# Chunk systems of an RWKV-7 group: 64x64 blocks in quadrants of TensorE, the inverse and its transpose both kept by products

## What was changed

- The two chunks of a tile are stacked on partitions 0 to 63 and 64 to 127, so that a head's system is 128x64 and not 128x128. Each product becomes two 64x64 matmuls, one in each diagonal quadrant of TensorE; the pair products and AH go over all four quadrants. U, X, Y, Ak, XT, Rb, Rk and their masks have half the width.
- The transpose of the inverse is no longer made by transposing X and copying it on ScalarE. It starts from the masked U plus identity, and each level adds the product with operands changed about (Y, XT) to it, on VectorE.
- On GpSimd a wait for the second chunk's state stands ahead of the third step of the sample state.
- The bonus products (bo) come before the pair products; the fold of the adaLN part 11 and its turning lie among the pair products of tile 0.
- Y2 and AH are signalled for each chunk; the two stores of the wkv state have a semaphore of their own.
- Ahead of the experts the gathered rows are copied (x_copy) before the gate weights and the counts; on ScalarE the squares of the sample rows stand behind the branch for overflowing experts and not ahead of it.

The core of the diff:

```diff
         fslot = [view(4096 * s, DC, 512) for s in range(FR)]
         inv = Region(0, 12288)
-        U, X, Y, Ak, XT = (inv.take(8, 128) for _ in range(5))
-        Rb, Rk = inv.take(16, 128), inv.take(16, 128)
+        U, X, Y, Ak, XT = (inv.take(8, CH) for _ in range(5))
+        Rb, Rk = inv.take(16, CH), inv.take(16, CH)
+        inv.at = 9216
...
             pool.wait_ge(sem("sample_red"), 2)
             step(pool.tensor_tensor(Sv, Sv, vec(2), ALU.mult))
             step(pool.tensor_tensor(Tv, vec(4), red.unsqueeze(2).to_broadcast(sh), ALU.mult))
+            pool.wait_ge(sem("state_done"), 2)
             step(pool.tensor_tensor(Sv, Sv, Tv, ALU.subtract))
             step(pool.tensor_tensor(Tv, vec(1), vrow, ALU.mult))
...
-                                       bank("U", t, g)[:, :], ACT.Copy), "U", t, g)
-
-            def xt_copies(t):
-                for l in range(LEVELS - 1):
-                    for g in range(2):
-                        wait_full(act, "XT", t, g, l)
-                        out(act.activation(XT[:, 4 * g:4 * g + 4, :].rearrange("p u n -> p (u n)"),
-                                           bank("XT", t, g, l)[:, :], ACT.Copy), "XT", t, g, l)
+                                       bank("U", t, g)[:, 0:256], ACT.Copy), "U", t, g)
...
             for r in range(4):
                 block_step(E - 4 + r, last=(r == 3))
 
-            act.activation(small[0:1, 40:41], eps1[0:1, :], ACT.Sqrt)
-            act.wait_ge(sem("ys_added"), 2 * E)
-            for k in range(2):
-                r = slice(64 * k, 64 * k + NB)
-                act.activation(fsq[r, 4, :], y_s[r, :], ACT.Square, accum_out=sss[r, :])\
-                   .then_inc(sem("samples_squared"), 1)
             n = act.alloc_register("act_block")
             c = act.alloc_register("act_over")
             act.reg_mov(n, E)
...
+            act.activation(small[0:1, 40:41], eps1[0:1, :], ACT.Sqrt)
+            act.wait_ge(sem("ys_added"), 2 * E)
+            for k in range(2):
+                r = slice(64 * k, 64 * k + NB)
+                act.activation(fsq[r, 4, :], y_s[r, :], ACT.Square, accum_out=sss[r, :])\
+                   .then_inc(sem("samples_squared"), 1)
             for t in range(2):
...
-            four = lambda m: m.unsqueeze(1).to_broadcast([P, 4, 128])
-            grp = lambda b: b[:, :].rearrange("p (u n) -> p u n", u=4)
+            four = lambda m: m.unsqueeze(1).to_broadcast([P, 4, CH])
+            eight = lambda m: m.unsqueeze(1).to_broadcast([P, 8, CH])
+            grp = lambda b: b[:, 0:4 * CH].rearrange("p (u n) -> p u n", u=4)
...
+            def half_mask(k, t, g, dst, n0, m):
+                wait_full(dve, k, t, g)
+                out(dve.tensor_tensor(dst[:, n0 + 4 * g:n0 + 4 * g + 4, :], grp(bank(k, t, g)), four(m), ALU.mult),
+                    k, t, g)
+
+            def u_mask(t):
+                for g in range(2):
+                    b, _, before, _ = where[("U", t, g)]
+                    dve.wait_ge(bank_out[b], before + 1)
+                    half_mask("U", t, g, XT, 0, mU0)
...
             def l_masks(t):
                 for g in range(2):
-                    u = slice(4 * g, 4 * g + 4)
-                    wait_full(dve, "L", t, g)
-                    out(dve.tensor_tensor(X[:, u, :], grp(bank("L", t, g)), four(mL[0]), ALU.mult), "L", t, g)
+                    half_mask("L", t, g, X, 0, mL[0])
                 for g in range(2):
-                    u = slice(4 * g, 4 * g + 4)
                     wait_out(dve, "L", t, g)
-                    tt(X[:, u, :], X[:, u, :], four(ident), ALU.add, name="x_init")
-
-            def pair_masks(t):
+                tt(X[:, :, :], X[:, :, :], eight(id64), ALU.add, name="x_init")
+                for g in range(2):
+                    wait_out(dve, "U", t, g)
+                tt(XT[:, :, :], XT[:, :, :], eight(id64), ALU.add, name="x_init")
...
+            def level_mask(t, g, l):
+                u = slice(4 * g, 4 * g + 4)
+                wait_full(dve, "Y", t, g, l)
+                out(dve.tensor_tensor(Y[:, u, :], grp(bank("Y", t, g, l)), four(mL[l]), ALU.mult), "Y", t, g, l)
+
+            def level_sum(k, t, g, l):
+                dst, u = (X if k == "X" else XT), slice(4 * g, 4 * g + 4)
+                wait_full(dve, k, t, g, l)
+                if l > 1:
+                    wait_out(dve, k, t, g, l - 1)
+                out(dve.tensor_tensor(dst[:, u, :], grp(bank(k, t, g, l)), dst[:, u, :], ALU.add), k, t, g, l)
...
             def level(t, l):
 
-                for g in range(2):
-                    u = slice(4 * g, 4 * g + 4)
-                    wait_full(dve, "Y", t, g, l)
-                    out(dve.tensor_tensor(Y[:, u, :], grp(bank("Y", t, g, l)), four(mL[l]), ALU.mult),
-                        "Y", t, g, l)
-
-                k, dst = ("X", X) if l < LEVELS - 1 else ("XT", XT)
-                for g in range(2):
-                    u = slice(4 * g, 4 * g + 4)
-                    wait_full(dve, k, t, g, l)
-                    if k == "XT" or l > 1:
-                        wait_out(dve, k, t, g, l - 1)
-                    out(dve.tensor_tensor(dst[:, u, :], grp(bank(k, t, g, l)), dst[:, u, :], ALU.add),
-                        k, t, g, l)
+                if l == 1:
+                    level_mask(t, 0, 1)
+                    level_mask(t, 1, 1)
+                if l < LEVELS - 1:
+                    level_sum("X", t, 0, l)
+                    level_sum("X", t, 1, l)
+                    level_sum("XT", t, 0, l)
+                    level_mask(t, 0, l + 1)
+                    level_sum("XT", t, 1, l)
+                    level_mask(t, 1, l + 1)
+                else:
+                    level_sum("XT", t, 0, l)
+                    level_sum("XT", t, 1, l)
...
 
+            u_mask(0)
             l_masks(0)
-            pair_masks(0)
-            for q in range(Q):
-                wait_full(dve, "bo", q)
-                out(dve.tensor_tensor(bv[:, q, :], bank("bo", q)[:, 0:NT], z[:, 8 + q, :], ALU.mult), "bo", q)
-            for q in range(Q):
-                wait_out(dve, "bo", q)
-
...
             state_sum(0)
+            u_mask(1)
             sa_sum(1)
             l_masks(1)
             state_sum(1)
-            pair_masks(1)
+            pair_masks(1, "Ak", "Rb", "Rk")
             for l in range(1, LEVELS):
...
             dve.wait_ge(sem("ld_mods"), 64)
+            x_copy(0)
             gate_weights()
             counts()
-            x_copy(0)
             glu_g(0)
...
             def pair_products(t, *ks):
 
-                tc = slice(P * t, P * t + P)
                 pairs = {"U": (bm, 0), "L": (None, 0), "Ak": (kap, 0), "Rb": (bm, 1), "Rk": (kap, 1)}
                 for k in ks:
-                    for g in range(2):
-                        o = start(k, t, g)
-                        for j in range(4):
-                            rows_, q = head(2 * j + g)
-                            a, kind = pairs[k]
-                            lhs = arp[rows_, q, t, 0, :] if a is None else a[rows_, q, tc]
-                            rhs = bm[rows_, q, tc] if a is None else arp[rows_, q, t, kind, :]
-                            mm = pe.matmul(o[:, P * j:P * j + P], lhs, rhs, start=True, stop=True)
-                        done(mm, k, t, g)
+                    o = [start(k, t, g) for g in range(2)]
+                    a, kind = pairs[k]
+                    for q in range(Q):
+                        for g, c in ((0, 0), (1, 1), (0, 1), (1, 0)):
+                            h = 2 * q + g
+                            rows_, _ = head(h)
+                            rc, n0 = slice(CH * c, CH * c + CH), P * t + CH * c
+                            lhs = arp[rows_, q, t, 0, rc] if a is None else a[rows_, q, n0:n0 + CH]
+                            rhs = bm[rows_, q, n0:n0 + CH] if a is None else arp[rows_, q, t, kind, rc]
+                            mm = pe.matmul(o[g][rc, CH * q:CH * q + CH], lhs, rhs, start=True, stop=True)
+                            if q == Q - 1 and (g, c) in ((0, 1), (1, 0)):
...
 
             def systems(t):
 
-                fours = lambda o, lhs, rhs, g: [
-                    pe.matmul(o[:, P * j:P * j + P], lhs[:, 4 * g + j, :], rhs[:, 4 * g + j, :],
-                              start=True, stop=True) for j in range(4)][-1]
-                for l in range(LEVELS - 1):
-                    if l > 0:
-                        for g in range(2):
-                            o = start("X", t, g, l)
-                            wait_out(pe, "Y", t, g, l)
-                            wait_out(pe, "XT", t, g, l - 1)
-                            done(fours(o, XT, Y, g), "X", t, g, l)
-                    for g in range(2):
-                        o = start("XT", t, g, l)
-                        if l == 0:
-                            pe.wait_ge(sem("x_init"), 2 * t + g + 1)
-                        else:
```

(182 more changed lines are left out.)

73 lines of the change are left out of this document (39 added, 34 removed).

## The computation

```python
def wkv_scan(S0, r, w, k, v, kk, a):          # 8 heads x 64, 256 prompt tokens
    def step(S, inp):
        r_t, w_t, k_t, v_t, kk_t, a_t = inp
        sa = jnp.einsum('bhij,bhj->bhi', S, -kk_t)
        S = (S * w_t[:, :, None, :] + sa[..., None] * (kk_t * a_t)[:, :, None, :]
             + v_t[..., None] * k_t[:, :, None, :])
        y = jnp.einsum('bhij,bhj->bhi', S, r_t)
        return S, y
    ...
# decoder_layer, all float32
h = rmsnorm(x, p['norm1_g']) * (1.0 + scale1) + shift1
proj = h @ p['w_in']
ya, new_shift, new_wkv = rwkv7_group(proj[..., :N_COLS_A], ...)
yb, new_conv, new_lru = rglru_group(proj[..., N_COLS_A:], ...)
x = x + gate1 * (jnp.concatenate([ya, yb], axis=-1) @ p['w_out'])
h2 = rmsnorm(x, p['norm2_g']) * (1.0 + scale2) + shift2
ff = moe_ffn(h2)      # top 4 of 32 experts, 3 matrices of 1024 x 1024 each
x = x + gate2 * ff
```

## Baseline

| | before |
|---|---|
| median of 3 runs | 1259.19 us |
| the profiled execution: its time, its span | 1260.21 us, 1258.4 us |
| TensorE matmul busy | 1187.7 us, 94% |
| VectorE, ScalarE, GpSimd busy | 470.6, 179.1, 77.1 us |
| DMA | 451.67 MB, mean 359 GB/s |
| chain that ended last | PE 70%, DMA 26%, DVE 2% |

### Its profile

One profiled execution on the slowest core, in us unless ns is written; L12 is line 12 of the kernel. 1 busy time (PEld: TensorE's weight loads), 2 busy tenths in 40 slices (PEclk: granted clock), 3 DMA queues, 4 the chain that ended last, 5 costly groups with the idle time before them and its releaser, 6 DMA issues.

```text
span 1258.4 us, 15583 instructions
## 1 busy us (share of the span) xinstructions
PE 1187.7 (94%) x6273; PEld 527.4 (42%) x6274; DVE 470.6 (37%) x898; ACT 179.1 (14%) x363; POOL 77.1 (6%) x97
## 2 busy tenths in 40 slices
PE   5999998998999999999999999999999999999994
PEld 3777697976333333333333323333333333333321
DVE  2328666666232323323223322433322233223323
ACT  3245312213100000100000000000100000000003
POOL 6000018211000000000000000000000000000001
PEclk9999989999899999999999999999999999999998
DMA  9974503048899999999999999999999999999993
GB/s 323 346 254 149 201 1 140 3 172 316 361 428 410 414 426 429 427 427 429 428 430 428 428 429 428 427 428 427 429 426 429 426 431 426 430 429 426 429 427 143
DMA packets 53232, 451.67 MB, mean 359 GB/s; under 512 B 6645, under 2 KB 8393, under 8 KB 28348
## 3 DMA queue, kind: packets, MB, share of 16 engines
q1 hardware_dynamic: 49842, 446.79, 85.6%
q10 hardware_dynamic: 3338, 4.13, 1.1%
HBM read 448.44 MB, written 2.47 MB: 358 GB/s over the span
## 4 chain that ended last, share of the span: by engine, by line
PE 70%; DMA 26%; DVE 2%; ACT 1%; issue 1%; SPq 0%; DVEq 0%; ACTq 0%
PE ps L2188 36%; DMA mem<-in_w_up_dram 23%; PE ps L1694 6%; PE ps L1645 5%; PE ps L2162 3%; PE ps L1807 3%; PE ps L2244 3%; DMA mem<-in_w_gate_dram 3%; PE ps L1954 2%; PE ps L1665 2%; PE ps L2178 2%; DVE mem L976 1%; PE ps L1675 1%; PE ps L1801 1%; PE ps L1704 1%
## 5 line engine op out<-in xcount | busy, mean ns | idle before, releaser
L2188 PE MATMUL ps<-mem 128*64 128x512 f32 x3072 | 688.0, 598 | 25.8 <-DMA mem<-in_w_up_dram 24.2
L2188 PEld LDWEIGHTS ps<-mem 128*64 128x64 f32 x3072 | 209.4, 137 | 476.0 <-issue 402.5
L1449 DVE TENSOR_TENSOR mem<-ps,mem 128x512 f32<-128x512 f32 x32 | 22.1, 692 | 211.0 <-PE ps L2188 211.0
L1471 DVE TENSOR_SCALAR mem<-ps 128x512 f32<-128x512 f32 x32 | 22.1, 692 | 201.5 <-PE ps L2188 201.5
L1645 PE MATMUL ps<-mem 128*128 128x128 f32 (+6 forms) x511 | 83.6, 299 | 12.1 <-DVE mem L1265 5.1
L1467 DVE TENSOR_SCALAR mem<-ps 128x512 f32<-128x512 f32 x32 | 22.1, 692 | 190.8 <-PE ps L2188 173.1
L885 ACT ACTIVATE mem<-mem 128x512 f32<-128x512 f32 x32 | 20.2, 630 | 493.7 <-DVE mem L1467 493.7
L1493 DVE SCALAR_TENSOR_TENSOR mem<-ps,mem 128x512 f32<-128x512 f32 x124 | 86.6, 740 | 0.5 <-PE ps L2244 0.4
L1645 PEld LDWEIGHTS ps<-mem 128*128 128x128 f32 (+6 forms) x511 | 63.9, 177 | 50.6 <-DVE mem L1478 27.0
L1694 PE MATMUL ps<-mem 128*128 128x264 f32 x352 | 81.1, 388 | 0.0
L2244 PE MATMUL ps<-mem 64*128 64x512 f32 x256 | 72.0, 640 | 0.8 <-DVE mem L1449 0.8
(11 more groups left out here) (286 smaller groups left out, 752.7 us busy)
## 6 DMA issues: line engine op xcount, KB each, us to landing
mem<-in_w_gate_dram SPq DMA_DIRECT2D x64, 2048.0 KB, 32.1
mem<-in_w_up_dram SPq DMA_DIRECT2D x64, 2048.0 KB, 33.9
mem<-in_w_down_dram SPq DMA_DIRECT2D x64, 2048.0 KB, 35.4
mem<-in_w_ada_dram SPq DMA_DIRECT2D x12, 2048.0 KB, 9.8
mem<-in_w_in_dram SPq DMA_DIRECT2D x5, 2048.0 KB, 11.6
mem<-in_w_out_dram SPq DMA_DIRECT2D x1, 4096.0 KB, 14.2
mem<-in_x_prompt_dram SPq DMA_DIRECT2D x1, 1024.0 KB
mem<-in_state_wkv_dram ACTq DMA_DIRECT2D x1, 1024.0 KB, 13.0
```

The costliest lines, as they stand in the source:

```text
L2188: mm = pe.matmul(bank_[64 * h:64 * h + 64, :], lhsT[:, s0:s0 + 64], w[:, k, 512 * h:512 * h + 512], start=(not bias and k == 0), stop=(k = ...
```

## Measured

Run time went down by 3.1%.

The changed kernel takes 1221.26 us (1221.02 to 1222.03, 4 runs) against 1260.4 us before (1258.63 to 1261.81, 4 runs), a ratio of 0.9691 with a 95% interval of 0.9674 to 0.9708: 39 us less, where 26 us less was forecast. The profiled execution spans 1219.2 us (before 1258.4), of which TensorE is busy 1153.2 us (before 1187.7).

The account below looks back on a forecast made before the run. The prediction took TensorE as busy nearly throughout where the change acts, with DMA engines mostly idle. Its terms, 17 + 2 + 9 - 4 + 1.5 + 0.5 = 26 us saved, gave 1233 us, range 1225 to 1245.

Parts of the forecast that it names:

- savings ahead of the experts move the end one for one: Experts' stream: runs at full rate from the first expert's gate products on, so time saved ahead moves the end equally.
- A level from 4.62 us to about 3.3: Levels of both tiles: alternating 64x64 products take 3.3 us a level; with LV, Z and AH about 8.5 us saved per tile.
- the prediction's way to a slower kernel: Quadrants do not overlap, a level takes 5.6 us, pair products longer, clock falls: about 1266 us; chance of slower 0.03.
- The pair products, about 2 us in all: Pair products: claimed to save about 2 us in all.
- Between the tiles 9 us from holding GpSimd back: Between the tiles: the new wait holds GpSimd back from the two x_init sums, 9 us gained.
- 4 are given back in level 3 of tile 1: Level 3 of tile 1: GpSimd's four later steps end after VectorE wants them, giving back about 4 us.
- Ahead of the experts 1.5 us: Ahead of the experts: x_copy comes 1.5 us earlier.
- tail 0.5 us: At the tail: perhaps 0.5 us saved.

## Review

### Why the prediction was right in direction and too small

**The main cause of the 39 us.** More than half comes from the chunk systems stacked as 64x64 blocks in two quadrants of TensorE that work at once: a level, one doubling step of the inverse, fell from 4.62 to 3.11 us. With LV, Z and AH, the products behind the levels, tile 0 lost 10.1 us; tile 1 lost about 9 us, measured without the wait that the change adds on GpSimd; and the smaller pair products took 2.4 us off ahead of tile 0. That is about 22 us. The changed job order ahead of tile 0 gave 5.5 us. The wait on GpSimd gave 7.3 us between the tiles and took 4.4 back in tile 1, 2.9 us in all. Three small edits behind the systems gave about 6 us; with them alone, on the old kernel, the time fell by 6.4 us (3.7 to 9.2). Nearly all of it reaches the end: the first expert product comes 35.5 us earlier, and the experts' stream behind it is full in both traces. The forecast had 26 us. What it lacks is 5.9 us ahead of tile 0, 2.7 ahead of the experts, 1.4 at the tail, 1.8 in the tiles, and 3.5 in two stretches for which it had no term (the sums over the state in tile 1 and the expert loop), less 2.3 us elsewhere.

**That savings ahead of the experts move the end one for one: right.** The first expert product starts at 284.5 and not 320.0 us, and the end comes 39.2 us earlier. The other 3.7 us are gained in the expert loop (1.8) and the tail (1.9).

**A level from 4.62 us to about 3.3, because 64x64 products in alternating quadrants overlap, 8.5 us a tile: right in mechanism, a little small.** It measured 3.11 us; tile 0 gained 10.1 us with LV, Z and AH. With the matmuls ordered chunk by chunk, so that the quadrants alternate only every four matmuls, a level took 3.80 us; with the transpose turned and copied as before it took 3.16. Without any overlap, at 0.058 us for each of 96 instructions, a level would take 5.6 us, an estimate from the rate in one quadrant. That was the prediction's way to a slower kernel, and no run came near it. So the overlap carries the gain, and the transpose kept by products hardly matters.

The Trainium skill, TensorEngine Tiling (Array Packing), Overview, says that the array can be set up as four independent 64x64 tiles. The trace agrees in the rates: 0.058 us from one start to the next in one quadrant, 0.029 on average in two, 0.015 in four.

**The pair products, about 2 us in all, and nothing for the new job order: the first term that failed.** The stretch from the last turns to the first product of tile 0's systems lost 7.9 us. The prediction priced only the smaller products there and had no term for the order of the jobs. With the old order put back in the changed kernel, that stretch took 17.8 us and not 12.3. The trace before shows three waits of TensorE in it, the first for nothing that the profile names, the other two for ScalarE, and behind them the bonus products at half the rate of the output projection, which has the same shape:

```profile
151.08 1.92 PE L1665 MATMUL ps<-mem 128*32 128x512 f32 x16 [0.55 <-issue]
153.80 1.02 PE L1962 MATMUL ps<-mem 128*16 128x512 f32 x2 [0.80 <-ACT mem L629]
...
162.36 2.39 PE L1985 MATMUL ps<-mem 32*128 32x320 f32 x8 [0.70 <-ACT mem L795]
...
165.99 3.89 PE L1994 MATMUL ps<-mem 128*128 128x264 f32 x8
...
285.86 1.95 PE L1954 MATMUL ps<-mem 128*128 128x264 f32 x8
```

```profile
166.00:169.80 3.80, 3.80 (x10) 2.87 (x10) 1.30 (x3) 0.46 (x1) 3.10 (x1) 0.50 0.00 0
```

The second fence is the row of the bonus products' stretch with its granted clock behind the busy times: 0.50, which is 1.2 GHz. The changed kernel runs them ahead of the pair products, at full clock, in 1.95 us. This was to be read beforehand: here the row that cost twice as much as its like stood at half the clock. The new order did not end the low clock altogether. Although TensorE has no wait from 149.9 us on, it was again granted 0.50 from 162.7 to 166.1 us, in the first levels of tile 0; before, it was 0.50 from 164.9 to 171.7 us. Why it fell there stays open.

**Between the tiles 9 us from holding GpSimd back, of which 4 are given back in level 3 of tile 1: right, both a little off.** The stretch between the tiles lost 7.4 us, the pair products of tile 1 included. Without GpSimd's wait the first product of tile 1 came 7.3 us later and LV of tile 1 2.9 us later, so the wait gives 7.3 and takes 4.4. The stall was foreseen (VectorE stood still for 3.27 us). Not foreseen was what came after: the products behind it ran at a granted clock of 0.50, 4.53 us for 80 instructions where tile 0 has 2.86. The row of that stretch, with the clock behind POOL's busy time:

```profile
212.00:216.40 4.40, 4.33 (x81) 4.36 (x83) 2.90 (x6) 0.00 (x0) 3.93 (x6) 0.50 0.01 4
```

The Trainium skill, GPSIMD Engine Reference, Key points, says that GpSimd shares its SBUF interfaces with VectorE, with contention for instructions that have two SBUF inputs. The trace agrees: sums with both inputs in SBUF took 9.38 us beside GpSimd and 1.42 without, and a sum that reads PSUM kept 0.42 us between two slowed ones.

**Ahead of the experts 1.5 us, tail 0.5 us: the second term that failed.** They gave 4.2 and 1.9 us; the three edits alone, on the old kernel, gave 6.4. Ahead of the experts the prediction priced only x_copy, the copy of the gathered rows that now comes earlier. Its 1.5 us is in the rows: TensorE waited 2.36 us for it before the change and 0.89 after. The rest is the semaphore split, which the prediction left out; its share is read from the rows and was not run apart. Before, ScalarE waited ahead of its gate loads for the store of the prompt's wkv state, and its last six squares of x1 came in a bunch when the store had landed:

```profile
297.33 0.35 ACTq L852 DMA_DIRECT2D mem<-mods_scratch  x1
...
298.80 1.99 ACT L842 ACTIVATE mem<-mem 128x264 f32<-128x264 f32 x6 [7.41 <-DVE mem L976]
```

They ended at 300.8 us. TensorE stood still for 1.03 us ahead of its last sums over these squares (0.29 after the change) and for 1.66 us behind them (not at all after it), and sixteen of the router's instructions (L1645) took 2.75 us in place of 1.97, with the granted clock at 0.50 for a part:

```profile
303.51 0.38 PE L2080 MATMUL ps<-mem 128*128 128x32 f32 x2 [1.66 <-issue]
```

After the change ScalarE's loads no longer wait, and its squares follow VectorE one by one:

```profile
259.57 0.35 ACTq L863 DMA_DIRECT2D mem<-mods_scratch  x1
...
268.68 0.42 ACT L853 ACTIVATE mem<-mem 128x264 f32<-128x264 f32 x1 [1.35 <-DVE mem L987]
```

At the tail the saving is two table loads of ScalarE. Before the change the branch lay between the squares of the sample rows and those of the prompt rows, and behind it the squares (L938) and the first root (L946) had a load each:

```profile
1246.10 1.28 ACT L938 ACT_TABLE_LOAD   x1
...
1249.31 1.28 ACT L946 ACT_TABLE_LOAD   x1
```

After it the squares follow each other, at 1208.13 and 1208.87, and neither they nor the roots have a load; the one that is left stands at 1198.36, where ScalarE waits anyway. The two loads are 2.56 us, of which 1.9 us show at the end. The Trainium skill, ScalarE: Activation LUTs, What ACT_TABLE_LOAD costs, gives about 1283 ns for the load; the trace has 1.28 us.

**What stays open.** The 1.7 us between SA and Y2 of tile 1 was not tested; Y2's products took 1.2 us in place of 2.0. The 1.8 us in the expert loop may lie in the scatter of single executions. With the matmuls ordered chunk by chunk an instruction costs 0.040 us, and which of them still overlap is not resolved. The share of the stacked blocks in tile 1 is what is left after the other parts; no run had the blocks alone.

### What to carry to other kernels

Price every part of a change, the order of jobs and the semaphores too, not only the part in its title: here the order, the waits and the edits behind the systems gave about 14 of the 39 us. Stack small independent systems so that successive matmuls fall in different quadrants, and interleave them one by one. Before moving work on one engine, look for rows of one shape with two prices: here they marked a lower clock (3.89 and 1.95 us) and sums beside GpSimd (9.38 and 1.41 us), and both prices went when the order or a wait was changed.

### What the runs showed of the hardware that was not expected

- The granted clock fell to 0.50 (1.2 GHz) behind short waits of TensorE of 0.6 to 1.1 us (the bonus products, with the old order) and behind a wait of 3.7 us (tile 1, level 4), but also, in the changed kernel at 162.7 us, behind 12 us in which TensorE's rows show no wait at all.
- The same twelve products ahead of the experts took 2.94 us in three of the seven traces, 5.58 in two and about 4.5 in two, with waits of 0.8 to 1.0 us in front of them in all. So a single execution may be 2.6 us longer for the clock alone, which is nearly as much as two of the experiments had to show.
- 64x64 instructions over all four quadrants start every 0.015 us on average, a quarter of the 0.058 us in one quadrant, and 0.029 us apart over two: each quadrant keeps its own pace beside the others.
